# Attention of the first two layers in units of two heads and both query blocks

### Which function is being tuned?

```python
for l in range(DEPTH):                       # DEPTH = 2
    h = rms_norm(x, attn_norm[l])
    proj = h @ w_in[l]
    ...
    o_a = neighborhood_attention(qa, ka, va, na_rpb[l])     # "near"
    # diff: p[:, 0] and p[:, 1] are two softmax maps of one head, of 32-wide q and k halves
    a = p[:, 0] - lam * p[:, 1]
    o_b = einsum('bhqk,bkhd->bqhd', a, v)                   # then rms_norm(o, subln_g) * (1 - lam_init)
    o_c = dilated_attention(qc, kc, vc, t5_dil)             # "dilated"
    o_d = mla_attention(q_nope, q_rope, k_nope, k_rope, v_d) # "latent", heads of 96 for scores
    mix = concatenate([o_a, o_b, o_c, o_d], axis=-1)
    x = x + mix @ w_o[l]
```

### What was edited?

The 20 pairs of a layer become 10 units. A unit is two heads of near, dilated or latent with both query blocks, or one diff head with both its maps and both query blocks. The scores of a unit take two banks, one per head or map. After the exponentials VectorE takes the reciprocals, and GpSimd multiplies the map by them ahead of the turning; of a diff unit only the second map is scaled (by minus lambda times its reciprocal), and VectorE then combines the two maps into one, which alone is turned. Values of near, dilated and latent stand still (64 columns, two heads side by side on the array's columns) and the turned map moves, 256 columns; the result is already turned and is split into high and low straight from PSUM, without a stay in the mixed-heads buffer. Diff keeps the map standing still, and its output alone is normed, stored and turned. The order of steps is written out, and weight tiles in the first layers are split in halves. The maps move from the work buffer into columns of the projection buffer that are free.

The parts below stand in the order of the file: common layout and order of steps, then TensorE's, ScalarE's, VectorE's and GpSimd's functions.

```diff
+FIRST_UNITS = [("latent", 0), ("latent", 1)] + [("diff", h) for h in range(4)] + [("near", 0), ("near", 1), ("dilated", 0), ("dilated", 1)]
...
+        mixT = Turned("mixsb", mix, lambda c: [(mixed, ("sb", c))], list(range(8)))
+        def mix_at(m, c):
...
+                if c in (6, 7, 0, 1):
+                    k = (6, 7, 0, 1).index(c)
+                    return ffT[:, k, 0:S], ffT[:, k, S:2 * S], (lo_turned, ("mix", m, c))
+                return hT_hi[:, c], hT_lo[:, c], (lo_turned, ("mix", m, 2 if c == 3 else c))
+            return hT_hi[:, c], hT_lo[:, c], (lo_turned, (mixT.name, mixT.order.index(c)))
...
+        probs = [proj[:, :, a:a + 512].rearrange("p t (k s) -> p t k s", k=2) for a in (0, 768, 1536)]
+        probsT = work[:, 0:2048].rearrange("p (b k c s) -> p b k c s", b=2, k=2, c=NT)
...
+        NU = len(FIRST_UNITS)
+        TURN_BANK = {(7, 1): 5, (8, 0): 4, (8, 1): 5, (9, 0): 4, (9, 1): 5}
...
+            front = project_steps(l) + [("out", n, half_) for half_ in range(2) for n in range(2)] + [("out", 2, 0), ("out", 3, 0)]
+            after = {5: [("latent",)], 6: [("latent_up",)], 7: [("latent_turn",)]}
+            def put(at, *step):
+                after.setdefault(at, []).append(step)
+            scores = (8, 9, 11, 12, 14, 15, 17, 18, 20, 21)
+            turns = ((10, 11), (12, 13), (14,), (15,), (17,), (18,), (19, 20), (21, 22), (23, 23), (24, 25))
+            values = (12, 14, 15, 16, 18, 19, 21, 23, 24, 26)
+            for at, n, half_ in ((22, 13, 0), (23, 13, 1), (25, 14, 0), (26, 14, 1), (26, 15, 0), (27, 15, 1)):
+                put(at, "split", n, half_)
+            for n, at in enumerate(scores):
+                if FIRST_UNITS[n][0] == "diff":
+                    put(at + 2, "combine", n)
+            for n, at in enumerate(scores):
+                put(at + 1, "exp", n)
+                put(at, "score", n)
+            for n, at in enumerate(scores):
+                put(at + 1, "scale", n)
+            for n, ats in enumerate(turns):
+                for k, at in enumerate(ats):
+                    put(at, "turn", n, k)
+            for n, at in enumerate(values):
+                put(at, "value", n)
+            put(19, "diff_end")
+            put(22, "diff_turn")
+            return [step for at, f in enumerate(front) for step in [f] + after.get(at, [])]
...
+            def unit_operands(n):
+                name, j = FIRST_UNITS[n]
                 if name == "latent":
...
+                    hs = (2 * j, 2 * j + 1)
+                    q = [[qkT[0:MLA_D, h, P * t:P * t + P] for t in range(NT)] for h in hs]
                     v = [[mla_v[:, c, h, :] for c in range(NT)] for h in hs]
...
+                    return q, [qkT[0:MLA_D, 4 + h, :] for h in hs], v, [(heads_a, (l, "q", 1)), (heads_v, (l, "k", 1))], [(up_a, (l, 1, "v"))]
                 if name == "diff":
...
+                    rows_ = [slice(64 * (j % 2) + 32 * k, 64 * (j % 2) + 32 * k + 32) for k in range(2)]
+                    q = [[qkT[r, 8 + j // 2, P * t:P * t + P] for t in range(NT)] for r in rows_]
+                    v = [[proj[:, c, 1280 + HD * j:1280 + HD * j + HD] for c in range(NT)]]
+                    g, ks = 1, [qkT[r, 10 + j // 2, :] for r in rows_]
+                else:
+                    g, col, c0 = {"near": (3, 512, 12), "dilated": (5, 2048, 0)}[name]
+                    rows_ = [slice(HD * k, HD * k + HD) for k in range(2)]
+                    q = [[qkT[r, c0 + j, P * t:P * t + P] for t in range(NT)] for r in rows_]
+                    v = [[proj[:, c, col + HD * h:col + HD * h + HD] for c in range(NT)] for h in (2 * j, 2 * j + 1)]
+                    ks = [qkT[r, c0 + 2 + j, :] for r in rows_]
+                return q, ks, v, [evacuated(l, g, t) for t in range(NT)], [evacuated(l, g + 1, t) for t in range(NT)]
+            def first_scores(n):
+                q, ks, _, ready, _ = unit_operands(n)
                 for event in ready:
                     w.wait_ge(*event)
+                wait_bank(4)
+                wait_bank(5)
+                for t in range(NT):
+                    for k in range(2):
+                        last = e.matmul(ps[:, 4 + k, S * t:S * t + S], q[k][t], ks[k], start=True, stop=True)
+                last.then_inc(*scored.inc((l, n)))
+                bank_free[4] = bank_free[5] = (topped, (l, n))
+            def first_turn(n, k):
+                b = TURN_BANK.get((n, k), TURNED)
+                w.wait_ge(*((diffed, (l, n)) if FIRST_UNITS[n][0] == "diff" else (scaled, (l, n, k))))
                 wait_bank(b)
...
+                for t in range(NT):
+                    for c in range(NT):
+                        last = e.transpose(ps[:, b, S * c + P * t:S * c + P * t + P], probs[n % 3][:, t, k, P * c:P * c + P], ident)
+                last.then_inc(*probs_turned.inc((l, n, k)))
+                bank_free[b] = unit_copied(l, n, k)
+            def first_values(n):
+                _, _, v, _, ready = unit_operands(n)
+                for event in ready + [unit_copied(l, n, k) for k in parts_of(n)]:
+                    w.wait_ge(*event)
+                wait_bank(SUM)
+                if FIRST_UNITS[n][0] == "diff":
+                    for t in range(NT):
+                        for c in range(NT):
+                            last = e.matmul(ps[:, SUM, HD * t:HD * t + HD], probsT[:, n % 2, 0, c, P * t:P * t + P], v[0][c],
+                                            start=c == 0, stop=c == 1)
+                    bank_free[SUM] = (diffed, (l, n, "out"))
+                else:
+                    for c in range(NT):
+                        for k in range(2):
+                            last = e.matmul(ps[HD * k:HD * k + HD, SUM, 0:S], v[k][c], probsT[:, n % 2, k, c, :],
+                                            start=c == 0, stop=c == 1)
+                    bank_free[SUM] = (lo_turned, ("mix", l, chunk_of(n)))
+                last.then_inc(*summed.inc((l, n)))
+            def diff_turn():
+                w.wait_ge(mixed_g, l)
                 wait_bank(TURNED)
...
                     wait_split(tile_, k)
...
+                    w.wait_ge(*ready)
                     for t in range(NT):
...
                             wait_bank(b)
...
+                        last = passes(ps[:, b, :], m_hi[:, P * t:P * t + P], m_lo[:, P * t:P * t + P],
                                       hi[:, k, :], lo[:, k, :], start and k == 0, stop and k == 3)
...
+                        out_products(l, n % 2, half_, ks, OUT_FIRST[n // 2], o_tiles[l][n], n < 2, n >= 2)
                 out_rest(l)
...
+                    if m == "sb":
                         split(tile_ + 2)
+                if m in (0, 1):
+                    split(tile_ + 2, half_)
                 if turns_late(m, g, n, half_):
...
+            def first_exps(n):
+                st = stats[:, n % 4]
+                w.wait_ge(topped, (l, n))
+                for t in range(NT):
+                    for k in range(2):
+                        a, pr = 2 * t + k, probs[n % 3][:, t, k]
+                        last = e.activation(pr, pr, ACT.Exp, bias=st[:, a:a + 1], scale=-1.0, accum_out=st[:, 4 + a:5 + a])
+                last.then_inc(*exped.inc((l, n)))
+            def first_copy(n):
+                w.wait_ge(probs_turned, (l, n, 0))
+                if n >= 2:
+                    w.wait_ge(summed, (l, n - 2))
+                e.activation(probsT[:, n % 2, 0], ps[:, TURN_BANK.get((n, 0), TURNED), :].rearrange("p (c s) -> p c s", c=NT), ACT.Copy
+                             ).then_inc(*probs_a.inc((l, n, 0)))
+            def first_mixed(n):
+                c = chunk_of(n)
+                w.wait_ge(summed, (l, n))
+                e.activation(mix_at(l, c)[0], ps[:, SUM, 0:S], ACT.Copy).then_inc(*hi_turned.inc(("mix", l, c)))
+            def diff_turn():
...
+                    return [t5_seen(j, t)] * 2, (d_t5_strip, "t5")
+                if name == "near":
+                    return [near_seen(h, t) for h in (2 * j, 2 * j + 1)], (g_na, ("mask", l))
+                return [t5_seen(H + h, t) for h in (2 * j, 2 * j + 1)], (d_t5_strip, "t5")
+            def first_tops(n):
+                neg = stats[:, n % 4, 0:4]
+                w.wait_ge(scored, (l, n))
+                if n >= 3:
+                    w.wait_ge(probs_turned, (l, n - 3, parts_of(n - 3)[-1]))
+                for t in range(NT):
+                    bias, ready = biases(n, t)
+                    w.wait_ge(*ready)
+                    for k in range(2):
+                        o, z = probs[n % 3][:, t, k], ps[:, 4 + k, S * t:S * t + S]
+                        if len(bias[k].shape) == 3:
+                            o, z = (q.rearrange("p (j c) -> p j c", c=64) for q in (o, z))
+                        last = e.tensor_tensor_reduce(out=o, in0=z, in1=bias[k], scale=-1.0, scalar=BIG, op0=ALU.add, op1=ALU.min,
```

(161 more changed lines are left out.)

211 lines of the change are left out of this document (59 added, 152 removed).

### What does the profiler show before the change?

The page is one execution under the profiler, slowest core; times in us unless marked ns, Lnnn a source line. Parts: engine busy times, 40 slices in busy tenths (PEclk is TensorE's granted clock), DMA queues, the critical chain, the costliest instruction groups (busy, mean ns, idle before and its releaser), DMA issues.

```text
span 1709.8 us, 26232 instructions
## 1 busy us (share of the span) xinstructions
PE 1656.2 (97%) x11341; PEld 1508.6 (88%) x11341; DVE 934.8 (55%) x1196; ACT 774.2 (45%) x959; POOL 102.6 (6%) x148
## 2 busy tenths in 40 slices
PE   7999999999999999899999979999999999799999
PEld 6887999989879999899998868999999998589998
DVE  4565645465655555654555545555655557665554
ACT  4444544354444444544346665343543435564342
POOL 2110000030100000100000000000000001510000
PEclk9999999999999999999999989999999999999999
DMA  8422655563235555455555324565555554155552
GB/s 278 129 99 75 197 179 191 173 197 99 99 97 192 193 176 193 144 177 190 180 173 172 124 75 138 185 194 176 175 192 176 191 178 133 65 170 181 189 180 91
DMA packets 202652, 274.35 MB, mean 160 GB/s; under 512 B 14004, under 2 KB 164618, under 8 KB 202538
## 3 DMA queue, kind: packets, MB, share of 16 engines
q1 hardware_dynamic: 202398, 272.64, 49.6%
q10 hardware_dynamic: 140, 0.04, 0.0%
HBM read 271.53 MB, written 1.13 MB: 159 GB/s over the span
## 4 chain that ended last, share of the span: by engine, by line
PE 90%; DVE 5%; ACT 3%; issue 1%; DMA 1%; ACTq 0%; POOL 0%; SPq 0%; DVEq 0%
PE ps L600 27%; PE ps L601 27%; PE ps L602 27%; PE ps L780 2%; PE ps L801 2%; DVE w_lo L1475 2%; PE ps L790 1%; DVE work L1992 1%; PE ps L953 1%; DVE hT_lo L1484 1%; DVE x L1585 1%; ACT w_hi L1131 1%; ACT work L1390 1%; DMA work<-in_t_table 0%; PE ps L610 0%
## 5 line engine op out<-in xcount | busy, mean ns | idle before, releaser
L1475 DVE TENSOR_TENSOR w_lo<-raw,w_hi 128x2048 fp32r<-128x2048 f32 (+1 forms) x247 | 564.8, 2288 | 497.5 <-ACT w_hi L1131 496.6
L600 PE MATMUL ps<-hT_hi,w_hi 128*128 128x256 f32 x2432 | 694.2, 285 | 0.4 <-DVE hT_lo L1484 0.4
L601 PE MATMUL ps<-hT_lo,w_hi 128*128 128x256 f32 x2432 | 688.4, 283 | 0.0
L602 PE MATMUL ps<-hT_hi,w_lo 128*128 128x256 f32 x2432 | 688.3, 283 | 0.0
L1131 ACT ACTIVATE w_hi<-raw 128x2048 fp32r<-128x2048 f32 (+1 forms) x247 | 471.2, 1909 | 418.3 <-PE ps L602 414.3
L600 PEld LDWEIGHTS ps<-hT_hi,w_hi 128*128 128x128 f32 x2432 | 466.2, 192 | 4.3 <-issue 0.7
L601 PEld LDWEIGHTS ps<-hT_lo,w_hi 128*128 128x128 f32 x2432 | 466.3, 192 | 3.2 <-issue 0.5
L602 PEld LDWEIGHTS ps<-hT_hi,w_lo 128*128 128x128 f32 x2432 | 466.2, 192 | 0.0
L600 PE MATMUL ps<-w_hi,ffT 128*128 128x512 f32 x528 | 208.9, 396 | 0.0
L601 PE MATMUL ps<-w_lo,ffT 128*128 128x512 f32 x528 | 208.6, 395 | 0.0
L602 PE MATMUL ps<-w_hi,ffT 128*128 128x512 f32 x528 | 208.5, 395 | 0.0
(11 more groups left out here) (190 smaller groups left out, 1212.7 us busy)
## 6 DMA issues: line engine op xcount, KB each, us to landing
raw<-in_ffn_w_gate_up SPq DMA_DIRECT2D x176, 512.0 KB, 4.7
raw<-in_ffn_w_down SPq DMA_DIRECT2D x44, 1024.0 KB, 4.9
raw<-in_w_gate SPq DMA_DIRECT2D x44, 512.0 KB, 3.9
raw<-in_w_up SPq DMA_DIRECT2D x44, 512.0 KB, 5.0
raw<-in_w_down SPq DMA_DIRECT2D x22, 1024.0 KB, 4.9
raw<-in_w_in SPq DMA_DIRECT2D x18, 1024.0 KB, 5.5
raw<-in_sb_w_in SPq DMA_DIRECT2D x12, 1024.0 KB, 5.3
raw<-in_w_o SPq DMA_DIRECT2D x16, 512.0 KB, 4.3
```

The costliest lines, as they stand in the source:

```text
L600: e.matmul(o, a_hi, b_hi, start=start, stop=False)
L601: e.matmul(o, a_hi, b_lo, start=False, stop=False)
L602: return e.matmul(o, a_lo, b_hi, start=False, stop=stop)
L1475: e.tensor_tensor(lo, r, hi.bitcast(F32), ALU.subtract).then_inc(*lo_split.inc(n))
```

### How fast was the old version?

| what | before |
|---|---|
| median of 3 runs, us | 1710.9 (1708.42 to 1710.92) |
| profiled execution, us | 1711.65 |
| its span, us | 1709.8 |
| TensorE matmuls busy | 1656.2 us, 97% |
| VectorE busy | 934.8 us, 55% |
| ScalarE busy | 774.2 us, 45% |
| GpSimd busy | 102.6 us, 6% |
| granted TensorE clock, mean | 0.991 |
| 50 to 150 us (layer 0's attention): TensorE / VectorE / ScalarE / GpSimd busy, us | 99.98 / 57.13 / 44.20 / 9.73 |
| 425 to 500 us (part of layer 1's): the same | 73.77 / 42.27 / 31.25 / 4.95 |

### What was expected?

The prediction took TensorE to bound the first two layers' attention. From 1711 us it took 36 for shorter attention work and 6 for mixed heads, and added 10 for new stalls: about 1680 us, range 1668 to 1698.

### Did it help?

Change in run time: -2.7%.

The changed kernel took 1663.9 us (four runs, 1662.4 to 1666.6) where the kernel before took 1710.2 us (1708.4 to 1710.9): a ratio of 0.9732, 95% interval 0.9715 to 0.975.

What follows compares the result with a forecast made beforehand.

Steps and rivals of the forecast that it cites:

- the main source of the gain: First two layers' attention: TensorE's scores, values and turning fall from about 100 us to 64, 36 us saved.
- the charge for new stalls: GpSimd's scaling between exponentials and turn: about 1.25 us per scaled map, new stalls 5 us per layer, 10 in all.
- the mixed heads: First two layers: only combined maps still turned, wait before the first output matmul gone in three places each; about 6 us saved.
- The bound: First two layers' attention: TensorE is the bound, its matmuls busy 99.98 us from 50 to 150 us in layer 0.
- the price of a unit: Scores on TensorE: 1.1 us a unit, from sliding-layer matmuls alternating between two row groups; latent 1.75; twenty units 25 us.
- The rival way to a slower end: Scaling wholly in TensorE's path for twenty units (50 us), array halves not overlapping (16 us less saved): about 1735 us; slower 0.07.

### Why was the prediction wrong?

The forecast was 1680 us, 1668 to 1698; the kernel took 1663.9. The direction and the main source of the gain were right; the charge for new stalls was not. Of the 16 us between forecast and result that charge makes up 9, the mixed heads 2, and idle time that got no term 2.

**The bound.** It was said that TensorE alone sets the end of these stretches. It did: between the end of layer 0's attention and that of layer 1's (called layer 1 below) 339.2 us became 316.9. Of these 22.3 us, 20.3 went from TensorE's matmuls for scores, values and turning and about 2 from its idle time; the large products stayed at 275.4 us.

**The main cause, and its size.** The forecast took 36 us from shorter attention work on TensorE in two layers. The trace of layer 1 has 18.1 us in one layer (scores 20.4 to 11.6, values 16.5 to 9.3, turns 9.6 to 7.5), so 36 in two. (Both sides of the forecast's subtraction stood some 7 us high, 100 us where twice layer 1 gives 93 and 64 where it gives 57; by luck that cancels.) This is the main cause of the gain, and two thirds of it is overlap: two heads of a unit stand on different rows of the array for the scores and on different columns for the values, and run side by side. With the scores of both heads put on the same rows the kernel took 1677.3 us, 13.4 more; with the values of both on the same columns 1672.5, 8.6 more. Together that is 22 us by medians (24 by twice the time of layer 1) of the 36. The rest is counted in the trace and was not tried by itself: a diff head's two maps are combined ahead of the turn, so that four blocks of values at 0.81 us do what eight did (3.3 us in a layer), and 64 transposes stand for 80 (2.2 us); what is left nets to under 1 us.

**Why it overlaps.** In the forecast the price of a unit was read from a stage that alternates two heads on two sets of rows, and I took the alternation for the reason. That was wrong: with the products of scores, or of values, issued head by head layer 1 stayed at 316.9 us to a tenth. What counts is where on the array the operands lie. (Scores on different rows also had a PSUM bank for each head; whether one bank would do was not tried.) The Trainium skill, page "TensorEngine Tiling (Array Packing)", section "Key Properties", says that different tiles of the array load and multiply in parallel, and that a change of tiling mode drains the engine. This case agrees with the first by the two runs above; for the second, turns right behind scores on 32 or 64 rows start with about 0.3 us of idle weight load, 32 such before the change and 16 after, which the profile books as "issue"; behind the latent scores on 96 rows none does.

**The mixed heads.** Six us were credited for no longer turning most mixed heads and not waiting ahead of the output products. Layer 1 shows 2.1 us less turning and 1.8 us less idle time: 7.8 us in two layers.

**The step that failed.** Ten us were charged for TensorE waiting on the new link, GpSimd's scaling between exponentials and turn. The trace has one such wait of 0.8 us in the whole run. The charge rested on no row; it was a caution. The forecast named the units with little slack, 0 and 6 (counted from 0), and then charged as if many waited. In the trace unit 0's first map is done 0.06 us ahead of its turn and unit 6's 1.5 us; no other scaled map is done less than 3.5 us ahead. Even the one wait came of a scaling that took 1.93 us beside a split by VectorE; in layer 0, with no split beside it, the same scaling took 1.07 us and the turn did not wait. With every scaling done twice, 33 us of GpSimd work more, the kernel took 1668.0 us, 4 more. And a map costs 1.04 us (the median) where 1.25 were assumed from two of 256 columns.

**What was left out.** Two things got no term, the split of weight tiles in halves and the new order of steps. TensorE's idle time ahead of the latent queries' stage fell by 1.0 us in layer 1, 2 us in two layers. With whole splits in these layers it rose by 0.2 us only, so most of that is not the halves'; what else made it was not tried. The halves shorten the one wait for a scaling: with whole splits it was 1.9 us, layer 1 took 1.25 us more, and the kernel took 1667.6 us. That is a loss avoided and no further gain over the kernel before. Summed up: 36 + 8 + 2 - 1 is 45 of the 46.3 us, and what is left is within the runs' spread of 4 us.

**The other side.** The rival way to a slower end needed all scaling on the path and no overlap in the array. Both were tried by themselves: no overlap costs 22 us, where 16 were put for it, and all scaling done twice 4 us, so even together they would not have eaten the gain. (Its 50 us for the scaling count two maps in each of twenty units; a diff unit scales one, and 32 maps of 1.25 us are 40.)

### What carries over to other kernels?

Two small products of float32 with at most 64 rows, or at most 64 standing columns, are worth laying on different rows or columns of the array; in this kernel that alone brought some 22 us, and the order in which they were issued did not matter. A new link in a chain is priced by the slack of the step that consumes it, unit by unit, from the written order: here one unit of ten had none, and a blanket charge of 10 us hid a fifth of the gain. Look also at what the engine beside it does meanwhile: the only wait came of a neighbour's split. Form a sum ahead of the turn where that is possible: it saves one turn and one product.

### What was not expected of the hardware?

**Order inside a unit.** The Trainium skill, page "TensorE: Matmul & The Clock Gate", section "The mechanism", says that matmuls start and end strictly in order of issue. With all four passes of one head issued ahead of the other's four, eight passes in order would leave little to overlap; the time of layer 1 did not change by 0.1 us, while the two heads on the same rows cost 0.86 us more per unit. By the start times, passes issued head by head started in pairs 13 ns apart (7 ns where the heads alternate) and on the same rows one by one, 0.22 us apart. The timeline of the first quarter microsecond of a unit, scores head by head and, below, scores on the same rows (start us, us, instruction and number):

```profile
92.45 0.49 PE L819 MATMUL ps<-qkT 64*128 64x256 f32 x2
```

```profile
76.65 0.48 PE L821 MATMUL ps<-qkT 32*128 32x256 f32 x1
```

Since two passes on the same rows never started that close, the pairs are most likely one pass of each head, and then passes of one head went past those of the other. That is argued and not shown: the records name no rows, and whether the instructions reached the array in the order in which the program has them cannot be read from them.

**GpSimd and VectorE hold each other up.** In the kernel after, the timeline of layer 1 around the scaling of unit 6 (start us, us, [idle]):

```profile
410.33 1.23 DVE L1523 TENSOR_TENSOR w_lo<-raw,w_hi 128x1024 fp32r<-128x1024 f32 x1 [0.69 <-ACT w_hi L1173]
...
414.33 3.02 POOL L2222 TENSOR_TENSOR proj<-proj,small 128x512 f32<-128x512 f32 x2 [9.04 <-DVE small L1721]
414.85 1.60 DVE L1523 TENSOR_TENSOR w_lo<-raw,w_hi 128x1024 fp32r<-128x1024 f32 x1 [0.42 <-ACT w_hi L1173]
```

A map of 128x512 takes 1.04 us (the median of 32) and a half split 1.2 us when alone. Here two maps took 3.0 us, where 2.1 would be two, and the split beside them 1.6. The Trainium skill, page "SBUF — State Buffer", section "SBUF: two separate sides", says that VectorE with two inputs in SBUF and GpSimd take turns at a shared port, each for a whole instruction; the longer times agree. The one wait in TensorE's path is of this kind, at unit 0 of layer 1:

```profile
372.92 1.20 DVE L1523 TENSOR_TENSOR w_lo<-raw,w_hi 128x1024 fp32r<-128x1024 f32 x1
373.09 1.93 POOL L2222 TENSOR_TENSOR proj<-proj,small 128x512 f32<-128x512 f32 x1 [21.53 <-DVE small L1721]
...
375.07 0.33 PE L829 MATMUL ps<-const,proj 128*128 128x128 f32 x1 [0.79 <-POOL proj L2222]
```

With a whole split of 2.26 us in that place the scaling took 2.99 us and the turn waited 1.9.

**A clock that fell in some runs.** Before the first layer's attention TensorE waits for a table. In the profile of the kernel before it waited 2.85 us and its granted clock was 0.71 and 0.61 in the next two stretches of 5 us, that is in part at 1.2 GHz; in the profile after it waited 1.19 us and the clock stayed at 1.00. But in the profile with the values issued head by head, where this part of the program is the same as after the change, the wait was 2.85 us again and the clock 0.63 and 0.69. Of the eight profiles six have a wait of 2.7 to 3.2 us and a lower clock behind it, and two a wait of 1.2 us and a clock of 1.00. The windows of the kernel before and, below, of the kernel after, 20 to 25 and 25 to 30 us (us, busy of PE, PEld, DVE, ACT, POOL, then clock, DMA share, GB/s):

```profile
20.00:25.00 5.00, 3.33 (x8) 1.95 (x9) 3.88 (x6) 4.85 (x12) 0.95 (x3) 0.71 0.60 181
25.00:30.00 5.00, 5.00 (x19) 4.82 (x18) 2.31 (x1) 0.59 (x1) 3.34 (x5) 0.61 0.05 12
```

```profile
20.00:25.00 5.00, 4.07 (x19) 3.20 (x20) 3.32 (x7) 4.84 (x11) 1.36 (x4) 1.00 0.55 169
25.00:30.00 5.00, 5.00 (x39) 4.98 (x38) 4.48 (x5) 3.98 (x10) 2.48 (x4) 1.00 0.07 16
```

With the values head by head the end of layer 0's attention came at 143.8 us and in the kernel after at 140.4, while layer 1 took the same time in both. So some 3.4 us of the 27.0 us between the two profiles at that point are the run's and not the change's, which is why the account above is taken from layer 1. The other 23.6 us agree with the 22.3 of layer 1.
